# Where the value rows are summed and who makes the one-hot rows: 88 groups instead of 64 in the first part of a PEER stage

## The chip, the cores and the metric

The kernel runs on one core of a Trainium2 chip. The metric is the device time of one execution in microseconds, the median over several runs. The core has a matrix engine (TensorE, PE in the profile), VectorE (DVE), ScalarE (ACT), GpSimd (POOL), SyncE (SP, which issues most transfers) and 16 DMA engines. Each engine works through its own instructions in order; engines wait for each other at semaphores.

## The reference

One layer of a diffusion backbone, all float32, for nine tiles of 128 tokens (one of context, eight of latent tokens), 1024 features. After a token mixer the layer adds a PEER block:

```python
q = (xb @ wq).reshape(T, PEER_HEADS, PEER_DQ)          # 8 heads, 256 wide
s1 = einsum('thd,kd->thk', q[..., :half], k1); s2 = einsum(... q[..., half:], k2)   # 128 keys each
v1, i1 = top_k(s1, 16); v2, i2 = top_k(s2, 16)
vs, flat = top_k(v1[..., :, None] + v2[..., None, :], 16)   # 16 of 256 pairs
e = i1[flat // 16] * 128 + i2[flat % 16]                    # 16 of 16384 experts
gate = softmax(vs)
a = einsum('td,thkd->thk', xb, u_tab[e])
out = einsum('thk,thkd->td', gate * gelu(a), v_tab[e])
```

So each token has 8 x 16 = 128 picks: a row of u is multiplied with the token, and a row of v is added with the resulting weight. x += gate2 * out and a norm follow.

## The kernel before

The last stage, `peer_stage`, serves the eight latent tiles (numbered 0 to 7 here) in two ways.

**Gathered tiles** (0, 4, 5, 6, 7; `GATHERED`). For each of the 128 picks POOL gathers a "row" by an indirect DMA (line 1782): for 128 tokens the expert's u and v, 8 KB each, 1 MB in all, into a ring of seven slots. Two rows are a group, 64 groups a tile. `dot_row` (line 2171) is VectorE's product of u with the tokens, ScalarE makes the gelu (1967), VectorE the weight (`weigh`, 2178). The v half is added in one of two ways. In the *first part*, ScalarE makes a diagonal matrix from each weight (2007) and PE adds the row by a matmul with it (`value_row`, 1858). In the *second part*, VectorE adds it with a multiply-add (`add_row`, 2187). A slot is free again when the row's v has been added; POOL waits for that (1779, 1781).

**Dense tiles** (1, 2, 3; `DENSE`). Their picks are turned into a full weight matrix of 384 tokens by 16384 experts. For four tokens at a time (a *batch*, 96 in all) VectorE compares a row of the numbers 0 to 127 with the picks: a plain one-hot row for the first key (2202) and one times the gate for the second (2204), four of each per batch in `spread_picks`. PE multiplies them (`make_gates`, 1849), and ScalarE copies the result to a staging buffer (`keep_gates`, 1980); eight batches fill a part, which SP writes to HBM in 2 MB (`store_part`). Then the tiles go through all 128 *blocks* of 128 experts: PE multiplies a u block with the tokens (`first_product`, 1900), ScalarE makes the gelu (2023), VectorE multiplies with the gates (`weigh_block`, 2216), PE multiplies with the v block (`second_product`, 1912). SP loads a u and a v block of 512 KB each for a block and 768 KB of gates for every fourth; u and v have two slots each.

**Order.** The first loop runs over the 64 groups of tile 0. Beside them stand the mixer's remaining tiles (groups 0 to 34), the *choices* of experts, one per head and tile (`choose_halves`, `choose_sums`, `choose_experts` on VectorE; query and score on PE, lines 1801 and 1810; their copies at 1934 and 1940 and the softmax's exp at 1944 on ScalarE), 35 of 64, and the batches: three or four per group in groups 36 to 60. Groups 36 to 41 have a choice as well. The second loop runs over the 256 groups of tiles 4 to 7, q = 0 to 255, with the other 29 choices, one per eight groups, and the 128 blocks, one per 15/8 groups, from q = 4 (`block_at`). The order of each engine's instructions is written out by these loops, for each engine by itself, and is the same list of groups, batches and blocks on all of them. In the first loop ScalarE does for a group: the gelu, the copies of a choice, the first batch's gate copy, two diagonals, the other gate copies, the exp of a choice:

```python
gelu_rows(g)
for c in choices_of(g): ... take_scores(c + 1); take_query(c + 2)
for batch in batches[:1]: keep_gates(batch)
act.wait_ge(*weighed.at(g + 1))
...  # two diagonals
for batch in batches[1:]: keep_gates(batch)
for c in choices_of(g): soften(c)
```

Staging uses two places: one over the mixer's vectors (`second_place`), one over the mixer's output weights (`first_place`).

## Time and profile before

| what | value |
|---|---|
| median of 3 runs | 3332.81 us (3329.82 to 3337.16) |
| profiled execution, own time | 3334.54 us |
| its span, first to last instruction | 3332.8 us |
| busy: PE, VectorE, ScalarE, POOL | 2803.0, 2843.7, 718.2, 1088.1 us |
| mean granted TensorE clock | 0.931 |
| DMA in all | 1121.59 MB, mean 337 GB/s |
| HBM read, written | 1072.57 MB, 46.71 MB |

Times inside the execution count from the span's start. A busy time of a group of instructions is the union of their records. Records of one engine overlap slightly, so that the pitch from start to start is shorter than a record's length. The waits name the engine whose event ended last. "DMA share" is the mean busy share of the 16 DMA engines.

### The profile page before, as it was taken

The numbers are of one execution on the slowest core, as the hardware profiler recorded it, in microseconds if no ns is written. First come the engines' busy times: TensorE is split into PE (matmuls) and PEld (weight loads), VectorE is DVE, ScalarE is ACT, GpSimd is POOL, SyncE is SP. The second block draws the span as 40 slices with busy tenths as digits, with TensorE's granted clock in tenths as the row PEclk, the third lists the DMA queues.
The fourth block names the chain that finished last, engine by engine and source line by source line (L and its number), as shares of the span: only waits on it lengthen the run. The fifth ranks groups of instructions, "written<-read, shape, count | busy, mean of one in ns | idle before, by whom it ended". The sixth has DMA issues, their size and how long they took to land.

```text
span 3332.8 us, 34530 instructions
## 1 busy us (share of the span) xinstructions
PE 2803.0 (84%) x10869; PEld 1626.4 (49%) x10869; DVE 2843.7 (85%) x6462; ACT 718.2 (22%) x1559; POOL 1088.1 (33%) x929
## 2 busy tenths in 40 slices
PE   6998999985888885884999898998989989999870
PEld 5864444443555554552555444544445545554430
DVE  3667888875888888997799999989899999998999
ACT  2312322311333333552011111110111111111101
POOL 0003565541111210223334334343433333434343
PEclk8998999987999998897999999999999999999995
DMA  9645998887665664799999999999999999999997
GB/s 401 228 159 218 352 365 312 290 298 270 230 222 219 244 221 166 265 326 361 369 399 414 407 409 395 408 400 400 396 402 407 412 414 403 400 415 401 394 398 271
DMA packets 272214, 1121.59 MB, mean 337 GB/s; under 512 B 24032, under 2 KB 96288, under 8 KB 188576
## 3 DMA queue, kind: packets, MB, share of 16 engines
q0 software_dynamic: 129024, 805.36, 61.5%
q1 hardware_dynamic: 143008, 314.01, 25.5%
q8 instruction: 88, 1.44, 0.2%
q14 instruction: 94, 0.77, 0.1%
HBM read 1072.57 MB, written 46.71 MB: 336 GB/s over the span
## 4 chain that ended last, share of the span: by engine, by line
DVE 37%; PE 12%; DMA 12%; DVEq 11%; issue 4%; ACT 1%; SPq 0%; POOL 0%; ACTq 0%; POOLq 0%
DVE late_vectors L2187 14%; DMA room<-in_uv,room 10%; DVEq L2185 8%; DVE room L2171 8%; PE banks L1801 4%; PE banks L1858 4%; PE banks L1819 3%; DVE hT_then_w_out L2204 3%; DVE hT_then_w_out L2202 2%; DMA scratch_gates<-hT_then_w_out 1%; DVE work L2090 1%; DVE work L2094 1%; DVE picked L2100 1%; DVE ind L2053 1%; DVE ind L2061 1%
## 5 line engine op out<-in xcount | busy, mean ns | idle before, releaser
L1782 POOL DMA_INDIRECT room<-in_uv,room x640 | 828.7, 1295 | 1729.6 <-DVE late_vectors L2187 1042.3
L1900 PE MATMUL banks<-hT_then_w_out 128*128 128x384 f32 x2048 | 725.8, 510 | 138.0 <-DMA hT_then_w_out<-in_u_turned 123.1
L2187 DVE SCALAR_TENSOR_TENSOR late_vectors<-room,wt,late_vectors 128x1024 f32<-128x1024 f32 x508 | 652.5, 1284 | 48.7 <-issue 2.2
L1900 PEld LDWEIGHTS banks<-hT_then_w_out 128*128 128x128 f32 x2048 | 400.0, 200 | 445.7 <-DMA hT_then_w_out<-in_u_turned 156.5
L2171 DVE CUSTOM_DVE_ANT_0 room<-room,h 128x1024 f32<-128x1024 f32 x384 | 463.5, 1219 | 40.0 <-DMA room<-in_uv,room 37.6
L1912 PE MATMUL banks<-hT_then_w_out 128*128 128x512 f32 x1024 | 460.7, 592 | 0.0
L1967 ACT ACTIVATE gelu<-dot 128x2 f32<-128x2 f32 x320 | 65.0, 203 | 1353.2 <-DVE dot L2171 1352.7
L1135 PE MATMUL banks<-hT_then_w_out,w 128*128 128x512 f32 x736 | 332.5, 611 | 9.5 <-ACT seen L1267 3.5
L2171 DVE CUSTOM_DVE_ANT_0 room<-room,next_h 128x1024 f32<-128x1024 f32 x256 | 312.1, 1219 | 31.4 <-DMA room<-in_uv,room 29.5
L1912 PEld LDWEIGHTS banks<-hT_then_w_out 128*128 128x128 f32 x1024 | 195.2, 191 | 246.7 <-issue 246.7
L1123 POOL DMA_INDIRECT room<-in_uv,cexpert x252 | 239.9, 952 | 167.3 <-DVE acc L1353 84.9
L1858 PE MATMUL banks<-room 128*128 128x512 f32 x512 | 258.7, 644 | 39.3 <-ACT room L2007 39.3
L1801 PE MATMUL banks<-h2T,wq 128*128 128x128 f32 x2048 | 250.7, 283 | 32.7 <-ACT sc L1940 23.3
L1801 PEld LDWEIGHTS banks<-h2T,wq 128*128 128x128 f32 x2048 | 248.2, 199 | 59.1 <-issue 50.7
L1912 PE MATMUL acc<-hT_then_w_out 128*128 128x512 f32 x512 | 247.7, 607 | 32.4 <-DVE hT_then_w_out L2216 32.4
L1135 PEld LDWEIGHTS banks<-hT_then_w_out,w 128*128 128x128 f32 x736 | 142.6, 196 | 188.9 <-issue 188.9
L1346 DVE CUSTOM_DVE_ANT_0 room<-room,acc 128x1024 f32<-128x1024 f32 x128 | 149.7, 1217 | 22.8 <-DMA room<-in_uv,cexpert 21.1
L1353 DVE SCALAR_TENSOR_TENSOR acc<-room,acc 128x1024 f32<-128x1024 f32 x121 | 155.8, 1288 | 15.4 <-DMA room<-in_uv,cexpert 5.5
L1858 PEld LDWEIGHTS banks<-room 128*128 128x128 f32 x512 | 98.9, 208 | 139.8 <-issue 139.1
L1912 PEld LDWEIGHTS acc<-hT_then_w_out 128*128 128x128 f32 x512 | 96.3, 192 | 136.9 <-issue 62.7
L2204 DVE TENSOR_SCALAR hT_then_w_out<-room,hT_then_w_out 128x128 f32<-128x128 f32 x384 | 132.1, 344 | 0.0
L1819 PE MATMUL banks<-hT_then_w_out,next_h 128*128 128x512 f32 x224 | 102.2, 605 | 19.1 <-DMA next_h<-scratch_cat 19.1
(359 smaller groups left out, 2985.5 us busy)
## 6 DMA issues: line engine op xcount, KB each, us to landing
hT_then_w_out<-in_u_turned SPq DMA_DIRECT2D x128, 512.0 KB, 11.5
hT_then_w_out<-in_uv SPq DMA_DIRECT2D x128, 512.0 KB, 8.1
w<-in_w_in SPq DMA_DIRECT2D x49, 512.0 KB, 6.5
room<-in_w_ada SPq DMA_DIRECT2D x12, 2048.0 KB, 17.4
late_vectors<-scratch_gates SPq DMA_DIRECT2D x32, 768.0 KB, 15.2
scratch_gates<-late_vectors SPq DMA_DIRECT2D x6, 2048.0 KB, 15.8
scratch_gates<-hT_then_w_out SPq DMA_DIRECT2D x6, 2048.0 KB, 16.5
room<-in_uv,room POOLq DMA_INDIRECT x640, 10.4
```

Source lines behind the costliest of these rows:

```text
L1123: nc.gpsimd.indirect_dma_start(out=ring[k % RS], out_offset=None, in_=t["uv_rows"], in_offset=bass.IndirectOffsetOnAxis(ap=s["cexpert"][:, ...
L1135: last = nc.tensor.matmul(reg(name)[:, a:b], w[:, PROJ[name], k, :], hT[:, k, P + a:P + b], start=(k == 0), stop=(k == KC - 1))
L1782: nc.gpsimd.indirect_dma_start(out=uv[:, row % RING, :], out_offset=None, in_=t["uv"], in_offset=bass.IndirectOffsetOnAxis(ap=expert[:, j ...
L1801: last = nc.tensor.matmul(ps_q[:, half, :], wq[:, k, (2 * h + half) * P:(2 * h + half + 1) * P], h2T[:, k, :], start=(k == 0), stop=(k == ...
L1819: last = nc.tensor.matmul(mix[:, a * BANK:(a + 1) * BANK], cat[:, k, :], wo[:, k, a * BANK:(a + 1) * BANK], start=(k == 0), stop=(k == KC ...
L1858: last = nc.tensor.matmul(acc0[:, a * BANK:(a + 1) * BANK], diag[:, k % DIAG, :], uv[:, k % RING, D + a * BANK:D + (a + 1) * BANK], start= ...
L1900: last = nc.tensor.matmul(ps_a, u_ring[:, b % 2, k, :], dense_h[:, k, :], start=(k == 0), stop=(k == KC - 1))
L1912: last = nc.tensor.matmul(y_sum[i][:, a * BANK:(a + 1) * BANK], acted[:, b % 2, i * P:(i + 1) * P], v_ring[:, b % 2, a * BANK:(a + 1) * BA ...
L2171: return nc.vector.tensor_tensor_reduce(out=uv[:, row % RING, 0:D], in0=uv[:, row % RING, 0:D], in1=of[:], scale=1.0, scalar=0.0, op0=ALU. ...
L2185: dve.drain()
L2187: nc.vector.scalar_tensor_tensor(out=sums, in0=value, scalar=weight, in1=sums, op0=ALU.mult, op1=ALU.add).then_inc(added.sem, 1)
L2204: last = nc.vector.tensor_scalar(onehot_rows[:, rows % 4, 0, k], names, turned_picks[:, i, 0, one], turned_picks[:, i, 2, one], ALU.is_equ ...
```

## The change

The first loop takes 24 more groups: the first 24 of tile 4, whose v rows PE now adds too, in other PSUM banks (`acc1`). At row 176 VectorE takes PE's sum over and goes on as before. The later loop keeps its 256 group numbers and starts at q = 24. Choices are 37 in the first loop: up to group 35 as before, then at groups 37, 39, 41, 50, 58, 66, 74 and 82. The 96 batches are spread over groups 36 to 82, 64 of them up to group 64: two in most groups, three in six, one in four. Blocks run from q = 30, one per 27/16 groups, to q = 244.

The plain one-hot rows move to ScalarE (`spread_columns`): the absolute difference of the numbers and the pick, then Relu(1 - that). PE waits for both halves of a batch. The two staging places swap; SP stores the first tile's y and loads the next h2 and x1 between the gate stores, and gates and u blocks wait for the stores of their own place only.

```diff
@@ -1489,7 +1489,10 @@
     LAST = (len(GATHERED) - 1) * T_GROUPS
-    EARLY_CHOICES = (NT - 1 - 4) * PH + 3
+    BESIDE = 24
+    FIRST_GROUPS = T_GROUPS + BESIDE
+    FIRST_ROWS = FIRST_GROUPS * GROUP
+    EARLY_CHOICES = 4 * PH + 5
     CHOICES = (NT - 1) * PH
@@ -1502,27 +1505,31 @@
-    early = [g for g in range(T_GROUPS) if not mixed_at(g)][:EARLY_CHOICES]
+    early = [g for g in range(36) if not mixed_at(g)]
+    early += [37, 39, 41, 50, 58, 66, 74, 82]
     def choices_of(g):
         return [early.index(g)] if g in early else []
+    def batches_until(g):
+        if g < 36:
+            return 0
+        if g <= 64:
+            return (g - 35) * 64 // 29
+        return min(BATCHES, 64 + (g - 64) * 32 // 18)
+
     def batches_of(g):
-        if g < 36 or g > 60:
-            return []
-        if g < 40:
-            return list(range(3 * (g - 36), 3 * (g - 35)))
-        return list(range(4 * (g - 37), 4 * (g - 36)))
-
-    TURN_PICKS = (35, 37, 44)
+        return list(range(batches_until(g - 1), batches_until(g)))
+
+    TURN_PICKS = (34, 36, 64)
     def block_at(b):
-        return 4 + (b * 15) // 8
+        return BESIDE + 6 + (b * 27) // 16
     def choice_at(c):
-        return 12 + (T_GROUPS // PH) * (c - EARLY_CHOICES)
+        return BESIDE + 8 + (T_GROUPS // PH) * (c - EARLY_CHOICES)
@@ -1574,8 +1581,8 @@
-        stage = [second_place[:, 0:4 * D].rearrange("p (e t) -> p e t", t=PART),
-                 first_place[:, 0:4 * D].rearrange("p (e t) -> p e t", t=PART)]
+        stage = [first_place[:, 0:4 * D].rearrange("p (e t) -> p e t", t=PART),
+                 second_place[:, 0:4 * D].rearrange("p (e t) -> p e t", t=PART)]
         onehot_rows = first_place[:, 4 * D:6 * D].rearrange("p (b s k n) -> p b s k n", b=4, s=2, k=HALF)
@@ -1712,12 +1721,16 @@
                     store_part(part)
-                for s in range(2):
-                    sp.wait_ge(*stage_out[s].at(16 * (PARTS // 2)))
+                    if part == 8:
+                        store_y(GATHERED[0] + 1, 2)
+                        load_h2(2)
+                    if part == 9:
+                        load_x1(1)
                 sp.wait_ge(*gates_made.at(2 * BATCHES))
                 for i, n in enumerate(DENSE):
                     sp.dma_start(dense_h[:, :, i * P:(i + 1) * P], t["h2T"][n]).then_inc(dense_in.sem, 16)
-                finished = [blocks_until(j * T_GROUPS + 2) + 1 for j in range(len(GATHERED) - 1)]
+                sp.wait_ge(*stage_out[0].at(16 * (PARTS // 2)))
+                finished = {blocks_until(j * T_GROUPS + 2) + 1: j for j in range(1, len(GATHERED) - 1)}
                 used = {query_before(PH * n - 1) + 2: n for n in (5, 6, 7)}
@@ -1725,6 +1738,8 @@
                         load = b // PER_LOAD
+                        if load == 0:
+                            sp.wait_ge(*stage_out[1].at(16 * (PARTS // 2)))
                         if load >= 2:
@@ -1775,10 +1790,10 @@
                             before = row - RING
-                            if before < PICKS:
+                            if before < FIRST_ROWS:
                                 pool.wait_ge(*summed.at(before + 1))
                             else:
-                                pool.wait_ge(*added.at(before - PICKS + 1))
+                                pool.wait_ge(*added.at(before - FIRST_ROWS + 1))
                         nc.gpsimd.indirect_dma_start(
@@ -1844,6 +1859,7 @@
                         pe.wait_ge(*rows_ready.at(rows + 1))
+                        pe.wait_ge(*columns_ready.at(rows + 1))
                         for k in range(HALF):
@@ -1854,10 +1870,13 @@
                     pe.wait_ge(*diagonal.at(k + 1))
+                    total = acc1 if k >= PICKS else acc0
+                    if k == PICKS:
+                        pe.wait_ge(*h2T_ready.at(NT - 1))
                     for a in range(2):
-                        last = nc.tensor.matmul(acc0[:, a * BANK:(a + 1) * BANK], diag[:, k % DIAG, :],
+                        last = nc.tensor.matmul(total[:, a * BANK:(a + 1) * BANK], diag[:, k % DIAG, :],
                                                 uv[:, k % RING, D + a * BANK:D + (a + 1) * BANK],
-                                                start=(k == 0), stop=(k == PICKS - 1))
+                                                start=(k % PICKS == 0), stop=(k in (PICKS - 1, FIRST_ROWS - 1)))
                     last.then_inc(summed.sem, 1)
@@ -1866,7 +1885,7 @@
                 query(1)
-                for g in range(T_GROUPS):
+                for g in range(FIRST_GROUPS):
                     for c in choices_of(g):
@@ -1906,7 +1925,7 @@
                         pe.wait_ge(*acc_read.at(2))
-                        pe.wait_ge(*h2T_ready.at(NT - 1))
+                        pe.wait_ge(*added.at(1))
                     for i in range(ND):
@@ -1970,6 +1989,24 @@
+                def spread_columns(batch):
+                    i, first = divmod(batch * BATCH, P)
+                    if batch == 0:
+                        act.wait_ge(*names_ready.at(1))
+                    if first == 0:
+                        act.wait_ge(*picks_ready.at(i + 1))
+                    if batch >= 2:
+                        act.wait_ge(*gates_made.at(2 * batch - 2))
+                    for k in range(BATCH):
+                        half, place = divmod(k, HALF)
+                        one = slice(first + k, first + k + 1)
+                        nc.scalar.activation(onehot_rows[:, (2 * batch + half) % 4, 1, place], names, ACT.Abs, scale=-1.0,
+                                             bias=turned_picks[:, i, 1, one])
+                    act.drain()
+                    for half in range(2):
+                        one_hot = onehot_rows[:, (2 * batch + half) % 4, 1]
+                        nc.scalar.activation(one_hot, one_hot, ACT.Relu, scale=-1.0, bias=1.0).then_inc(columns_ready.sem, 1)
+
                 def keep_gates(batch):
@@ -1986,9 +2023,11 @@
                 take_query(1)
-                for g in range(T_GROUPS):
+                for g in range(FIRST_GROUPS):
                     for n in mixed_at(g):
                         root_next(n)
+                    if g == T_GROUPS + 2:
+                        root_last(1)
                     gelu_rows(g)
@@ -1998,6 +2037,8 @@
                     batches = batches_of(g)
+                    for batch in batches[:2]:
+                        spread_columns(batch)
                     for batch in batches[:1]:
@@ -2006,7 +2047,10 @@
                                              scale=wt[:, g % 4, k % GROUP:k % GROUP + 1]).then_inc(diagonal.sem, 1)
-                    for batch in batches[1:]:
+                    for batch in batches[1:2]:
+                        keep_gates(batch)
+                    for batch in batches[2:]:
+                        spread_columns(batch)
                         keep_gates(batch)
@@ -2022,7 +2066,7 @@
-                for q in range(LAST):
+                for q in range(BESIDE, LAST):
                     gelu_rows(T_GROUPS + q)
@@ -2183,7 +2227,13 @@
                     dve.drain()
-                    if row % PICKS:
+                    if row == FIRST_ROWS:
+                        for i in range(2):
+                            dve.wait_ge(*stage_out[i].at(16 * (PARTS // 2)))
+                        dve.wait_ge(*summed.at(FIRST_ROWS))
+                        nc.vector.scalar_tensor_tensor(out=sums, in0=value, scalar=weight, in1=acc1, op0=ALU.mult,
+                                                       op1=ALU.add).then_inc(added.sem, 1)
+                    elif row % PICKS:
                         nc.vector.scalar_tensor_tensor(out=sums, in0=value, scalar=weight, in1=sums, op0=ALU.mult,
@@ -2199,8 +2249,6 @@
                             one = slice(first + half * HALF + k, first + half * HALF + k + 1)
-                            nc.vector.tensor_scalar(onehot_rows[:, rows % 4, 1, k], names, turned_picks[:, i, 1, one],
-                                                    None, ALU.is_equal)
                             last = nc.vector.tensor_scalar(onehot_rows[:, rows % 4, 0, k], names,
@@ -2227,11 +2275,20 @@
                 dve.drain()
-                for g in range(T_GROUPS):
+                for g in range(FIRST_GROUPS):
                     for n in mixed_at(g):
                         residual(n)
-                    dot_row(2 * g, h2)
-                    dot_row(2 * g + 1, h2).then_inc(dotted.sem, 1)
+                    if g == T_GROUPS:
+                        dve.wait_ge(*h2_in[1].at(16))
+                    dot_row(2 * g, h2_of[g // T_GROUPS])
+                    dot_row(2 * g + 1, h2_of[g // T_GROUPS]).then_inc(dotted.sem, 1)
+                    if g == T_GROUPS + 1:
+                        dve.wait_ge(*summed.at(PICKS))
+                        dve.wait_ge(*x1_in.at(16))
+                        dve.wait_ge(*gate2_in.at(32))
+                        finish_sums(acc0, x1[:], acc0)
+                    if g == T_GROUPS + 3:
+                        finish_norm(1, x1[:])
                     if g == 0:
@@ -2261,31 +2318,24 @@
-                for q in range(LAST + 1):
+                for q in range(BESIDE, LAST + 1):
                     j, g = divmod(q, T_GROUPS)
                     group = T_GROUPS + q
                     if q < LAST:
                         if g == 0:
                             dve.wait_ge(*h2_in[(j + 1) % 2].at(16 * (j // 2 + 1)))
                         dot_row(2 * group, h2_of[(j + 1) % 2])
-                    if q:
+                    if q > BESIDE:
                         weigh(group - 1)
-                        if q == 1:
-                            dve.wait_ge(*stage_out[0].at(16 * (PARTS // 2)))
                         add_row(2 * group - 2)
                     if q < LAST:
                         dot_row(2 * group + 1, h2_of[(j + 1) % 2]).then_inc(dotted.sem, 1)
-                    if q:
+                    if q > BESIDE:
                         add_row(2 * group - 1)
                     if g == 0:
                         dve.drain()
                         dve.wait_ge(*x1_in.at(16 * (j + 1)))
-                        if q == 0:
-                            dve.wait_ge(*summed.at(PICKS))
-                            dve.wait_ge(*gate2_in.at(32))
-                            finish_sums(acc0, x1[:], acc0)
-                        else:
-                            finish_sums(sums, x1[:], sums)
+                        finish_sums(sums, x1[:], sums)
                     if g == 2:
```

Left out are the declarations of the new semaphore and of `acc1`, and the bookkeeping of which block number a store or load of a tile follows.

## Rows read from the trace of the kernel before

**Rows 1.** Stages; columns are busy PE, PEld, DVE, ACT, POOL; PEclk, DMA share, GB/s.
```profile
1231.00:1306.00 75.00, 53.34 (x290) 42.19 (x289) 64.15 (x257) 31.68 (x51) 9.73 (x10) 0.89 0.50 170
1345.00:1538.50 193.50, 166.16 (x778) 111.26 (x779) 190.30 (x720) 97.56 (x145) 45.49 (x41) 0.95 0.92 312
1601.00:3235.80 1634.80, 1486.44 (x4583) 804.95 (x4581) 1489.48 (x2850) 212.11 (x546) 639.65 (x474) 0.97 1.00 404
3235.80:3332.80 97.00, 5.42 (x12) 2.20 (x12) 88.34 (x124) 12.44 (x24) 32.97 (x22) 0.55 0.75 292
```

**Rows 2.** Stretches of line 2171 alone (dots, two records each): busy DVE, PEclk, DMA.
```profile
1231.00:1538.50 307.50, 66.30 (x112) 0.91 0.77 261
...
1231.00:1306.00 75.00, 9.48 (x16) 0.89 0.50 170
```

**Rows 3.** Waits from 1601.0 to 3235.8 us: total, times, longest.
```profile
PE banks L1900 <- DMA hT_then_w_out<-in_u_turned: 78.8, 38, 6.0
...
DVE room L2171 <- DMA room<-in_uv,room: 52.5, 61, 1.7
...
PE acc L1912 <- DVE hT_then_w_out L2216: 30.1, 17, 4.0
PE banks L1810 <- ACT qs L1934: 23.6, 11, 3.4
```

**Rows 4.** Line 2216, a block's weighing: ns min/median/max, first and last start.
```profile
L2216 DVE TENSOR_TENSOR hT_then_w_out<-hT_then_w_out,late_vectors x128: 550/551/560, 1594.7 to 3235.8; 128x384 f32<-128x384 f32 x128
```

**Rows 5.** Timeline of VectorE in a batch: start, duration.
```profile
1357.27 0.28 DVE L2202 TENSOR_SCALAR hT_then_w_out<-room,hT_then_w_out 128x128 f32<-128x128 f32 x1
1357.46 0.34 DVE L2204 TENSOR_SCALAR hT_then_w_out<-room,hT_then_w_out 128x128 f32<-128x128 f32 x1
1357.72 0.28 DVE L2202 TENSOR_SCALAR hT_then_w_out<-room,hT_then_w_out 128x128 f32<-128x128 f32 x1
```

**Rows 6.** Timeline of ScalarE in the mixer: Relu with bias, Exp, scaled copy.
```profile
287.28 2.17 ACT L1267 ACTIVATE seen<-banks,cols 128x128 f32<-128x128 f32 x8 [0.28 <-PE banks L1178]
289.53 1.06 ACT L1271 ACTIVATE seen<-seen 128x1024 f32<-128x1024 f32 x1
290.65 1.57 ACT L1275 ACTIVATE room<-room,seen 128x128 f32<-128x128 f32 x5
```

**Rows 7.** Timeline of ScalarE in group 37, with a choice; idle time in brackets.
```profile
1251.47 0.20 ACT L1967 ACTIVATE gelu<-dot 128x2 f32<-128x2 f32 x1 [0.58 <-DVE dot L2171]
1253.35 0.37 ACT L1940 COPY sc<-banks 128x256 f32<-128x256 f32 x1 [1.67 <-DVE work L2054]
1260.25 0.37 ACT L1934 COPY qs<-banks 128x256 f32<-128x256 f32 x1 [6.53 <-PE banks L1801]
...
1262.00 0.68 ACT L2007 ACTIVATE room<-ident,wt 128x128 f32<-128x128 f32 x2
...
1265.42 1.04 ACT L1980 COPY late_vectors<-acc 128x512 f32<-128x512 f32 x1 [1.80 <-PE acc L1849]
1266.48 1.28 ACT L1944 ACT_TABLE_LOAD   x1
```

**Rows 8.** Timeline of PE in the second part: a query, then products.
```profile
2375.03 3.73 PE L1801 MATMUL banks<-h2T,wq 128*128 128x128 f32 x32
...
2402.43 1.88 PE L1912 MATMUL acc<-hT_then_w_out 128*128 128x512 f32 x4
...
2407.58 5.32 PE L1900 MATMUL banks<-hT_then_w_out 128*128 128x384 f32 x16
2412.74 1.88 PE L1912 MATMUL acc<-hT_then_w_out 128*128 128x512 f32 x4
```

**Rows 9.** Timeline of VectorE over one group of the second part.
```profile
2499.21 1.22 DVE L2171 CUSTOM_DVE_ANT_0 room<-room,next_h 128x1024 f32<-128x1024 f32 x1
...
2504.33 0.55 DVE L2216 TENSOR_TENSOR hT_then_w_out<-hT_then_w_out,late_vectors 128x384 f32<-128x384 f32 x1
```

**Rows 10.** DMA issues of the u blocks: KB each, median us to landing.
```profile
hT_then_w_out<-in_u_turned SPq DMA_DIRECT2D x128, 512.0 KB, 11.5
```

6 lines of the change are left out of this document (4 added, 2 removed).

## The prediction, made before the change ran

> **What bounds the kernel now.** Four stretches are told apart by the table of stages and by the counts of row dot products [rows 1, 2]. The first 1231.0 us hold everything up to group 35 of the first part; the change leaves their order alone apart from one transpose moved by a group, so they stay at 1231. Groups 36 to 63 take 307.5 us (112 records of line 2171, four to a group). From 1345.0 on, when each group holds four batches of the weight matrix, VectorE is busy 190.3 of 193.5 us: it is the limit there, while the DMA engines stand at a share of 0.92, and at only 0.50 in the choice groups just before. So the first part has room on the DMA side.
>
> From 1601.0 to 3235.8 the picture turns: the DMA share is 1.00 at 404 GB/s, PE is busy 1486.4 and VectorE 1489.5 of 1634.8 us. The waits of this stretch [rows 3] show who is late: VectorE stood 52.5 us for gathered rows, PE 78.8 us for the u blocks, both for DMA. The 128 block weighings run from 1594.7 to 3235.8 [rows 4], so a block takes 1641.1 / 127 = 12.92 us. The bytes agree: 1.875 groups of 2.097 MB, and 1.245 MB of u, v and a quarter of a gate load, are 5.177 MB, or 401 GB/s. **The second part is at DMA's pace, with VectorE and PE close behind.** After the last weighing 97.0 us of VectorE work remain, with PE busy for 5.4 of them.
>
> **The change, part by part.**
>
> *One-hot rows.* VectorE now does both compares of a pick in 0.45 us (starts 1357.27, 1357.46, 1357.72): 0.19 for the plain one, 0.26 for the weighted one [rows 5]. The plain one goes: 384 x 0.19 = 73 us off VectorE.
>
> ScalarE gets, for a batch, four Abs of 128x128 with a bias by partition, a drain, and two Relu of 128x256 in place. The trace shows neither in this form. The nearest are a Relu with the same operands from PSUM, eight in 2.17 us, and a scaled copy within SBUF, five in 1.57 us; with the 0.39 us of a single one the latter gives a pitch of 0.295 [rows 6]. The drain between the first two rows leaves 0.08 us. A copy of 128x256 takes 0.37 us [rows 7], the Exp of 128x1024 here 1.06; nearest the copy I take 0.42 for such a Relu, 0.33 + 0.42 for two that overlap. Sum: 4 x 0.295 + 0.09 + 0.08 + 0.75 = 2.10 us. If nothing overlapped it would be 2.5; a gain is excluded, since these are instructions added to an engine that works in order, but all of it may lie beside waits, at no cost. With the copy of the gate matrix, 1.04 [rows 7], about 1.0 of it in its queue, a batch costs ScalarE 3.1 us, against 1.03 on VectorE.
>
> *Groups 36 to 87.* The 96 batches are spread over groups 36 to 82, eight choices stand among them, and 24 groups of the second gathered tile follow the first tile's. VectorE needs 52 x 2.4 (two dots and a weighing) + 96 x 1.03 + at most 11 for each choice (the 75 us window of rows 1 and 2 holds four choice groups of 18.8, with 2.4 of dots and three batches of 1.8 in each): some 312 us. ScalarE needs more:
> - 96 batches x 3.1 = 298;
> - 52 groups x 0.9 (gelu 0.2, two diagonals 0.68) = 47;
> - eight choice groups. There ScalarE has ahead of its batches the copy of the scores, which came 1.9 us after the gelu, and the copy of the query, for which it stood 6.53 us waiting on PE [rows 7]. That query ran after PE had idled, at a granted clock of 0.89 of 2.4 GHz in the window [rows 1]; the same 32 matmuls take 3.73 in the second part [rows 8]. With PE busier I take 3.9 of wait. With 1.7 for the scores, 0.74 of copies, 0.5 of exp and two table loads of 1.28: 9.4 each, 75 together (96 with the slow query);
> - two waits for transposed picks, 3.5 each, one square root with its loads, 3, and six groups of three batches, in which the third waits for its matmuls, 1.1 each: 17;
> - groups 83 to 87 have no batch and run as fast as rows arrive: some 14 above ScalarE's own time.
>
> That is 451, say **450 us**. DMA has 109 MB of rows and 25 MB of gate stores, with loads 137 MB; at the 340 GB/s of this mix (170 GB/s at a share of 0.50) that is 402 us, beside it. So ScalarE's queue replaces VectorE as the limit. PE's new wait for the plain rows stands ahead of the group's value rows, and these wait for the diagonals too, which stand behind two spreads and a gate copy on ScalarE; behind them wait the ring slots and POOL's next gather. I keep 400 as the lower end and 490 (slow queries, no overlap) as the upper one.
>
> A table switch costs here what its record says: the load at 1266.48 starts 0.02 us after the copy before it ended [rows 7]. The Trainium skill, "ScalarE: Activation LUTs", section "What ACT_TABLE_LOAD costs", adds a drain of about 1.38 us to each switch; by it, as an estimate, the sixteen switches would cost 22 us more and the sum below would be 3366. No such gap is in the row, so the sum goes without.
>
> *Stage swap, stores, transition.* Buffers change places, and SP stores the first tile's y and loads the next h2 and x1 between gate stores 8 and 10: three transfers of 512 KB (about 4 us of DMA, in the 137 MB). SP waits there for the first tile's norm, which VectorE makes in group 67, as store 8 falls due at batch 72, near group 69; so nothing. Were it late, gate stores 9 to 11 would stand behind it, and ScalarE's copies behind those. In the first row added by VectorE a wait for PE's sums and both stores is new; behind it stand the dots and the POOL slots. The batches end some seven groups earlier, so 0 to 5 us, and I take nothing. PE's first u block now lands while groups 83 to 93 run; from group 88 to the first weighing seven groups of 5.12 us [rows 9] are 36; DMA has about 47 us of work then, partly before. I take **40**. The old transition took 56.2 us (1538.5 to 1594.7).
>
> *Blocks.* A block now has 1.6875 groups: 4.784 MB, at the measured pace 12.92 x 4.784 / 5.177 = 11.94 us for DMA. VectorE: 12.92 less its 52.5 us of waits is 12.51, less 0.1875 x 5.12 is 11.55. PE: its busy time is 1486.4 / 127 = 11.70, and 30.1 + 23.6 us of waits for VectorE and ScalarE [rows 3] add 0.42: 12.12. By starts alone it is less: 5.16 and 5.15 for a block's products [rows 8], 27 x 4.1 / 128 = 0.87 for queries and scores: 11.2. So PE lies between 11.2 and 12.1, DMA at 11.94. I take **12.1**, nearer to PE as it has really run in this stretch, with its waits: 127 x 12.1 = 1537 us. The fetch of u is no limit yet: u(b) is issued when block b-3 is done, lands 11.5 us later [rows 10], and its first product and the second product of b-1 follow, 10.3: 21.8 us for two blocks.
>
> *Tail.* Blocks end at group 244 in place of 242 of the later loop: 97.0 less two groups, **86**.
>
> **Sum:** 1231 + 450 + 40 + 1537 + 86 = 3344 us of span, against 3332.8; the profiled execution's own time was 3334.5, 1.7 above its span and 1.7 above the median, so 3344 stands for the median too. That is 0.3% slower: the DMA time that the first part could have hidden is given back by ScalarE's queue and by PE.
>
> **Rivals.**
> 1. *DMA paces the blocks, not PE.* PE's surplus over 11.2 is stalls and slow clock that vanish when it is busier. For it: a granted clock of 0.97 still leaves some; against: its waits for VectorE and ScalarE grow as blocks come closer. Price: 127 x 0.16 = 21 us, so 3323. This ends on the faster side, from a block of 12.0 us down.
> 2. *ScalarE's queue hides.* If choices overlap with batches, groups 36 to 87 come down to DMA's 402: 3296 with blocks of 12.1. For it: VectorE and PE have slack there; against: the queue is in order and its sum alone is 450.
> 3. *Both parts at DMA's pace:* 1231 + 402 + 40 + 1516 + 86 = 3275. The Trainium skill, "Perfetto Trace Analysis", section "Identifying the Most-Contended Engine", advises interleaving regimes whose busiest engine differs; by that rule this would be the outcome. The trace agrees on the regimes (share 0.50 to 0.92, then 1.00) but not on free ScalarE time.
> 4. *The u loop stalls.* If landings grow to 15 us, two blocks take 25.3: 12.6 a block, 3407. For it: PE already waits 38 times for u; against: DMA would then be less crowded.
>
> That the moved groups stay where they were can't be: the loop bounds are constants.
>
> **Chances.** Forecast 0.46 (3329 to 3360), rival 1 0.20, rival 2 0.12, rival 3 0.10, rival 4 0.12. A measurement of this kernel tells about 0.2% from no change, so "same" is 3326 to 3339: 0.12 of the forecast and 0.07 of rival 1, 0.19. Faster: 0.13 + 0.12 + 0.10 = 0.35. Slower: 0.34 + 0.12 = 0.46. Cases of both signs are likely; the forecast's own range is 3329 to 3360. The range for 8 in 10 goes from 3280 (leaving out most of rival 3) to 3395 (leaving out rival 4's upper end).
>
> **What would show it.** Right: dots of group 88 start near 1681; between 1245 and 1600 ScalarE's busy time per group is some 7 us and VectorE waits for gelu, not the reverse; DMA share there 0.85 to 0.95; weighings 12.1 us apart from about 1721; PE's clock near 1.0 with few waits for u. Wrong: group 88 before 1655 (rival 2), weighings at 11.95 with PE waiting for u as before (rival 1), or VectorE waiting for ScalarE's block gelus throughout (rival 4).

## The result, and the profile after the change

The median of 4 runs is 3356.55 us (3350.09 to 3359.46) beside 3333.48 us for the kernel before in the same session (4 runs, 3329.82 to 3337.16). The ratio is 1.0067, with a 95% interval of 1.0053 to 1.0081: slower by 0.7%. The forecast was 3344 in a range from 3280 to 3395, with "slower" as the likeliest sign. The profiled execution took 3350.09 us, with a span of 3348.4 us; it is the shortest of the four, so its terms are some 6 us below the median.

The table of stages of the kernel after, cut at the same events as [rows 1] (columns: length, then busy time and records of PE, PEld, DVE, ACT and POOL, granted clock, DMA share, GB/s). The first row is groups 36 to 87, the second an inner part of it, then the start of the blocks, the 127 block periods and the tail:

```profile
1228.00:1666.00 438.00, 344.71 (x1412) 215.16 (x1413) 304.90 (x939) 338.67 (x884) 110.36 (x104) 0.91 0.85 308
1240.00:1600.00 360.00, 283.11 (x1208) 182.60 (x1207) 250.53 (x773) 287.65 (x751) 82.52 (x80) 0.91 0.83 298
1665.80:1725.00 59.20, 16.23 (x60) 9.90 (x58) 33.05 (x47) 2.01 (x10) 22.69 (x14) 0.60 0.94 374
1725.00:3262.40 1537.40, 1442.70 (x4492) 782.12 (x4492) 1359.84 (x2616) 204.60 (x512) 584.02 (x427) 0.99 0.99 397
3262.40:3348.40 86.00, 7.49 (x12) 2.97 (x12) 78.69 (x112) 12.03 (x22) 27.37 (x18) 0.54 0.71 270
```

The first dot of a group and the block weighings give the borders. The weighings of the 128 blocks, in the view of one source line, answer to [rows 4]:

```profile
L2264 DVE TENSOR_TENSOR hT_then_w_out<-hT_then_w_out,late_vectors x128: 550/551/634, 1725.0 to 3262.4; 128x384 f32<-128x384 f32 x128
```

Group 36 starts at 1227.9, group 88 at 1665.8, the first weighing at 1725.0, the last at 3262.4, and the span ends at 3348.4. Term by term beside the sum of the prediction:

| term | predicted | after |
|---|---|---|
| up to group 36 | 1231 | 1227.9 |
| groups 36 to 87 | 450 | 437.9 |
| group 88 to the first weighing | 40 | 59.2 |
| 127 block periods | 1537 | 1537.4 (12.11 each) |
| after the last weighing | 86 | 85.9 |
| span | 3344 | 3348.4 |

So the second part did get shorter: 1537.4 us for the blocks in place of 1641.1 [rows 4], and 11 us less tail. All of that, 115 us, and some more went into the stretch from group 36 to the first weighing: 497.1 us in place of 363.7 (1231.0 to 1594.7). The question for the runs is why that stretch takes 497 us when the DMA share of its first 438 us is only 0.85, and whether a block has to take 12.11.

The waits from 1228.0 to 1666.0 (who, for whom, total, times, longest) show the limit of the first stretch:

```profile
DVE wt L2222 <- ACT gelu L1986: 43.6, 35, 3.7
DVE room L2215 <- DMA room<-in_uv,room: 31.3, 20, 4.2
...
PE banks L1865 <- ACT hT_then_w_out L2008: 29.7, 24, 2.7
...
PE acc L1865 <- ACT hT_then_w_out L2008: 23.7, 25, 4.4
```

VectorE stands at the weighing (line 2222) for ScalarE's gelu, and PE stands twice, before each half of a batch, for ScalarE's Relu (line 2008). ScalarE's own timeline over one group with two batches shows why:

```profile
1405.84 0.20 ACT L1986 ACTIVATE gelu<-dot 128x2 f32<-128x2 f32 x1
1405.92 1.27 ACT L2003 ACTIVATE hT_then_w_out<-room,hT_then_w_out 128x128 f32<-128x128 f32 x4
1407.26 0.72 ACT L2008 ACTIVATE hT_then_w_out<-hT_then_w_out 128x256 f32<-128x256 f32 x2
1407.89 1.26 ACT L2003 ACTIVATE hT_then_w_out<-room,hT_then_w_out 128x128 f32<-128x128 f32 x4
1409.22 0.72 ACT L2008 ACTIVATE hT_then_w_out<-hT_then_w_out 128x256 f32<-128x256 f32 x2
1409.85 1.05 ACT L2017 COPY hT_then_w_out<-acc 128x512 f32<-128x512 f32 x1
1410.69 0.68 ACT L2048 ACTIVATE room<-ident,wt 128x128 f32<-128x128 f32 x2
1411.27 1.03 ACT L2017 COPY late_vectors<-banks 128x512 f32<-128x512 f32 x1
1412.10 0.20 ACT L1986 ACTIVATE gelu<-dot 128x2 f32<-128x2 f32 x1
```

No line has a wait in brackets: from gelu to gelu ScalarE works 6.26 us without a gap. A batch's one-hot rows take 1.97 us of it (1405.92 to 1407.89), its gate copy 0.84. VectorE's work for the same group is 2.4 + 2 x 1.03 = 4.5 us.

For the blocks, the waits from 1725.0 to 3262.4 answer to [rows 3]:

```profile
PE banks L1919 <- DMA hT_then_w_out<-in_u_turned: 86.7, 51, 6.2
DVE hT_then_w_out L2264 <- ACT hT_then_w_out L2067: 77.8, 22, 20.9
...
DVE room L2215 <- DMA room<-in_uv,room: 39.0, 46, 1.7
...
PE acc L1931 <- DVE hT_then_w_out L2264: 2.4, 3, 1.1
```

PE still stands for u, 86.7 us in place of 78.8. It hardly stands for VectorE any more, 2.4 us here, and not at all for the copy of a query. (The 20.9 in the second row is the first block's and belongs to the start.)

Last, the start of the blocks. The DMA issues on SP's queue from 1630 on (start, length of the issue), and PE's first product of a block with the wait ahead of it, both from the timeline of the kernel after:

```profile
1636.44 0.37 SPq L1687 DMA_DIRECT2D scratch_gates<-late_vectors  x1
1636.86 40.82 SPq L1731 DMA_DIRECT2D hT_then_w_out<-scratch_h2T  x3
1677.73 19.53 SPq L1738 DMA_DIRECT2D hT_then_w_out<-in_u_turned  x1
...
1717.06 7.37 PE L1919 MATMUL banks<-hT_then_w_out 128*128 128x384 f32 x16 [42.85 <-DMA hT_then_w_out<-in_u_turned]
```

The three transfers of the dense tiles' transposed tokens (512 KB each, line 1731), right behind the last gate store, keep SP for 40.8 us, the first u block's issue takes 19.5 more, and PE stands 42.85 us. In the kernel before the same three issues took 10 us in all. The lists of DMA issues (KB each, median us from issue to landing), first from 1560 to 1600 of the kernel before:

```profile
hT_then_w_out<-scratch_h2T SPq DMA_DIRECT2D x3, 512.0 KB, 13.6
```

and from 1630 to 1730 of the kernel after:

```profile
hT_then_w_out<-scratch_h2T SPq DMA_DIRECT2D x3, 512.0 KB, 50.1
```

Those loads are written as 512-byte pieces (for each feature chunk, 128 tokens of a tile). In the kernel before, VectorE stood at the first weighing for most of the time that they took, no ring slot came free, and from 1571.6 on POOL issued no gather for 25.6 us, as its timeline shows (idle time in brackets):

```profile
1571.61 0.94 POOL L1782 DMA_INDIRECT room<-in_uv,room  x1 [0.85 <-DVE late_vectors L2187]
1598.14 1.68 POOL L1782 DMA_INDIRECT room<-in_uv,room  x1 [25.60 <-DVE late_vectors L2187]
```

After the change they run beside the gathers. The DMA queues from 1637 to 1682 of the kernel after (packets, MB, share of the 16 engines; q0 carries the gathers, q1 SP's transfers):

```profile
q0 software_dynamic: 2035, 14.84, 80.9%
q1 hardware_dynamic: 6077, 3.09, 22.9%
```

In 45 us SP's queue moved 3.09 MB in three times as many packets as the gathers' queue needed for 14.84 MB.

### The profile page after: what moved, and what is told of

Its sections match the earlier page's. It is cut to its first block, busy times and chain, and to the rows that moved or that the text cites. A ratio compares the mean times of both kernels' runs of the same rounds, so it can differ in the third digit from the quotient of the medians.

```text
span 3348.4 us, 35326 instructions
## 1 busy us (share of the span) xinstructions
PE 2863.3 (86%) x11061; PEld 1650.3 (49%) x11061; DVE 2718.7 (81%) x6030; ACT 900.6 (27%) x2183; POOL 1083.8 (32%) x929
## 4 chain that ended last, share of the span: by engine, by line
PE 40%; DMA 16%; DVE 7%; ACT 7%; DVEq 3%; issue 2%; SPq 2%; ACTq 1%; POOL 0%; POOLq 0%
DMA hT_then_w_out<-in_u_turned 13%; PE banks L1919 12%; PE banks L1931 8%; PE banks L1816 6%; PE banks L1877 5%; PE acc L1931 4%; PE banks L1834 3%; DVE late_vectors L2237 3%; ACT hT_then_w_out L2003 2%; DVEq L2229 2%; DMA room<-in_uv,room 1%; SPq L1731 1%; DMA scratch_gates<-hT_then_w_out 1%; DVE room L2215 1%; ACT hT_then_w_out L2017 1%
## 5 line engine op out<-in xcount | busy, mean ns | idle before, releaser
L1919 PE MATMUL banks<-hT_then_w_out 128*128 128x384 f32 x2048 | 702.7, 497 | 129.9 <-DMA hT_then_w_out<-in_u_turned 129.6
L2237 DVE SCALAR_TENSOR_TENSOR late_vectors<-room,wt,late_vectors 128x1024 f32<-128x1024 f32 x460 | 590.8, 1284 | 44.0 <-issue 1.8
L1919 PEld LDWEIGHTS banks<-hT_then_w_out 128*128 128x128 f32 x2048 | 388.3, 194 | 429.3 <-DMA hT_then_w_out<-in_u_turned 174.9
L2215 DVE CUSTOM_DVE_ANT_0 room<-room,h 128x1024 f32<-128x1024 f32 x384 | 463.8, 1219 | 34.7 <-DMA room<-in_uv,room 32.7
L1877 PE MATMUL banks<-room 128*128 128x512 f32 x704 | 355.0, 650 | 65.7 <-ACT room L2048 65.4
L1931 PEld LDWEIGHTS banks<-hT_then_w_out 128*128 128x128 f32 x1024 | 194.8, 190 | 245.7 <-issue 245.7
L1877 PEld LDWEIGHTS banks<-room 128*128 128x128 f32 x704 | 139.8, 210 | 223.2 <-issue 223.2
L2067 ACT ACTIVATE hT_then_w_out<-banks 128x384 f32<-128x384 f32 x128 | 62.9, 491 | 596.7 <-PE banks L1919 596.6
L2252 DVE TENSOR_SCALAR hT_then_w_out<-room,hT_then_w_out 128x128 f32<-128x128 f32 x384 | 107.7, 353 | 47.6 <-PE banks L1865 24.1
## 6 DMA issues: line engine op xcount, KB each, us to landing
hT_then_w_out<-in_u_turned SPq DMA_DIRECT2D x128, 512.0 KB, 11.3
```

The source lines that it names most:

```text
L1877: last = nc.tensor.matmul(total[:, a * BANK:(a + 1) * BANK], diag[:, k % DIAG, :], uv[:, k % RING, D + a * BANK:D + (a + 1) * BANK], start ...
L1919: last = nc.tensor.matmul(ps_a, u_ring[:, b % 2, k, :], dense_h[:, k, :], start=(k == 0), stop=(k == KC - 1))
L1931: last = nc.tensor.matmul(y_sum[i][:, a * BANK:(a + 1) * BANK], acted[:, b % 2, i * P:(i + 1) * P], v_ring[:, b % 2, a * BANK:(a + 1) * BA ...
L2215: return nc.vector.tensor_tensor_reduce(out=uv[:, row % RING, 0:D], in0=uv[:, row % RING, 0:D], in1=of[:], scale=1.0, scalar=0.0, op0=ALU. ...
L2237: nc.vector.scalar_tensor_tensor(out=sums, in0=value, scalar=weight, in1=sums, op0=ALU.mult, op1=ALU.add).then_inc(added.sem, 1)
L2252: last = nc.vector.tensor_scalar(onehot_rows[:, rows % 4, 0, k], names, turned_picks[:, i, 0, one], turned_picks[:, i, 2, one], ALU.is_equ ...
```

## The experiments

Three causes were put to the test, each against the rival that its part owes its time to something else: that ScalarE's queue costs groups 36 to 87 their time; that the late start of the blocks comes from the small pieces of three loads; and that the blocks are held at 12.11 us by when u is asked for. Each is one edit, made alone, and two of them were also made to the kernel before. The segments of the runs of the changed kernel, in us, from the same five events in one profiled execution each:

| kernel | up to group 36 | groups 36 to 87 | start of blocks | block period | tail | span |
|---|---|---|---|---|---|---|
| after | 1227.9 | 437.9 | 59.2 | 12.11 | 85.9 | 3348.4 |
| e1: larger pieces | 1236.3 | 439.2 | 45.0 | 12.11 | 85.9 | 3344.7 |
| e2: u asked for first | 1227.6 | 436.5 | 60.1 | 11.88 | 85.9 | 3319.2 |
| e3: e1 and e2 | 1227.1 | 444.9 | 43.2 | 11.84 | 85.9 | 3304.9 |
| e4: plain rows on VectorE | 1236.8 | 412.1 | 58.3 | 12.07 | 85.9 | 3326.2 |
| e7: all three | 1230.3 | 413.2 | 44.9 | 11.89 | 85.9 | 3284.8 |

No edit touches the first column: its 10 us are the scatter of single executions, and a difference of medians is read with that in mind. The change itself has only the four runs above; "below the change" sets the median of other runs, made later, beside theirs. The kernel before ran each time, with medians of 3333.48, 3334.07 and 3333.87 us.

### e1: the dense tiles' tokens in larger pieces

```diff
-        dense_h = first_place[:, 4 * D:4 * D + ND * D].rearrange("p (k n) -> p k n", k=KC)
+        dense_h = first_place[:, 4 * D:4 * D + ND * D].rearrange("p (i k n) -> p i k n", i=ND, k=KC)
...
-                    sp.dma_start(dense_h[:, :, i * P:(i + 1) * P], t["h2T"][n]).then_inc(dense_in.sem, 16)
+                    sp.dma_start(dense_h[:, i], t["h2T"][n]).then_inc(dense_in.sem, 16)
...
-                        last = nc.tensor.matmul(ps_a, u_ring[:, b % 2, k, :], dense_h[:, k, :], start=(k == 0),
+                        last = nc.tensor.matmul(ps_a, u_ring[:, b % 2, k, :], dense_h[:, :, k, :], start=(k == 0),
```

A tile's 4 KB per partition then lie in one piece.

> The changed kernel with the three dense tiles kept tile by tile in SBUF, so that their loads have pieces of 4 KB instead of 512 B (nothing else differs). Theory A (the first u block is late because the dense loads, in 512-byte pieces, creep beside the gathers: they landed at 1680.9, 1700.8 and 1715.8 us, the u block behind them at 1717.0): the loads land within 15 us of the last gate store, block 0 is weighed about 40 us after the dots of group 88 instead of 59.2, and the run is some 17 to 20 us faster than the changed kernel (3356.6), so 3337 to 3340. Rival (the last gate store in 512-byte pieces, landed at 1661, is what holds the queue): the start of the blocks moves by under 6 us.

Measured: 3339.64 us (12 runs), ratio to before 1.0022 (1.0009 to 1.0034), 16.9 us below the change as made. The list of DMA issues from 1640 to 1730 of e1:

```profile
hT_then_w_out<-scratch_h2T SPq DMA_DIRECT2D x3, 512.0 KB, 24.8
```

Landing takes 24.8 in place of 50.1 us (theory A had said within 15), and the start of the blocks 45.0 in place of 59.2 (theory A: about 40). The same bytes, on the same queue at the same point, in pieces eight times as long: the size of the pieces was the cause of 14 of the 19 us by which the prediction's 40 was short. The rest is no longer u's. In e1 PE took the first u block at 1693.25, and VectorE did not stand for the weighing at 1720.5: it came there late, since its own seven groups before it waited for gathered rows, as the waits from 1675.5 to 1720.5 of e1 show:

```profile
DVE room L2215 <- DMA room<-in_uv,room: 12.9, 10, 2.1
```

PE's matmul that now reads the tokens in three stretches of 128 costs nothing visible: the 16 matmuls of a block take 5.33 us in both kernels (median of blocks 5 to 127), and the block period is 12.113 beside 12.106.

### e2: u asked for ahead of the v of the block before

```diff
-                for b in range(BLOCKS):
-                    if b >= 2:
-                        sp.wait_ge(*a_done.at(b - 1))
-                    sp.dma_start(u_ring[:, b % 2], t["u_turned"][b]).then_inc(u_in[b % 2].sem, 16)
+                for step in range(BLOCKS + 1):
+                    if step < BLOCKS:
+                        b = step
+                        if b >= 2:
+                            sp.wait_ge(*a_done.at(b - 1))
+                        sp.dma_start(u_ring[:, b % 2], t["u_turned"][b]).then_inc(u_in[b % 2].sem, 16)
+                    if step == 0:
+                        continue
+                    b = step - 1
...
```

The lines that load the gates and v of b follow unchanged. SP's queue works in order. As written, u(b) stands behind v(b-1), and that one waits until the second product of block b-3 has read its slot. The slot of u(b) is free earlier, when the first product of b-2 is done.

> The changed kernel with one change of order on SP: the u load of block b is issued before the v load of block b-1, so it no longer stands behind the wait for the second product of block b-3. Theory B (the block period of 12.11 us is set by u loads that are issued late; PE stood 86.7 us for them, DMA share 0.99 at 397 GB/s): PE's waits for u fall under 50 us and the period falls to 11.8 to 11.95, so 20 to 40 us less: 3316 to 3337. Rival (DMA itself is the limit at 4.784 MB a block, 11.94 us, or its queues only trade places): the period stays at 12.0 to 12.15 and the time within 10 us of 3356.

Measured: 3320.95 us (7 runs), ratio to before 0.9964 (0.9952 to 0.9977), 35.6 us below the change. The window of the 127 periods of e2, in the columns of the table of stages:

```profile
1724.20:3233.30 1509.10, 1447.91 (x4492) 789.68 (x4492) 1361.32 (x2616) 202.34 (x512) 567.61 (x427) 0.98 1.00 405
```

and one of its waits:

```profile
DVE room L2220 <- DMA room<-in_uv,room: 63.2, 75, 1.7
```

PE's wait for u is gone from the list, the DMA share goes from 0.99 to 1.00 and its rate from 397 to 405 GB/s, and a block takes 1509.1 / 127 = 11.88 us. VectorE's wait for gathered rows grows from 39.0 to 63.2 us: now the transfers themselves are the limit. SP's own waits in the kernel after show what held u, in the same stretch of blocks:

```profile
SPq L1749 <- PE banks L1931: 1390.2, 126, 17.9
```

Line 1749 is the load of v; in all 126 blocks SP stood there for a second product, and never at u's own wait. (In the kernel before it stood there as well, 1491.6 us in 126 blocks; what that cost there is the question of e5.) In e2 the two waits share the time:

```profile
SPq L1740 <- PE banks L1924: 730.6, 125, 13.1
SPq L1754 <- PE banks L1936: 647.3, 126, 12.5
```

A u block also lands sooner after its issue, in 8.0 us by the median in place of 11.3: in the kernel after it is issued 0.4 us behind a v block of the same size, in e2 some 5 us away from the nearest v block.

### e3: both

The edits of e1 and e2 together.

> Both edits of the two runs before. If A and B hold, their gains add, as they are at different places: 3297 to 3320, below the kernel before. If only A holds: 3337 to 3345. If neither: 3350 to 3360.

Measured: 3309.54 us (6 runs), ratio 0.9935 (0.9921 to 0.9949). 47.0 us below the change, where e1 and e2 alone gave 16.9 + 35.6 = 52.5. The start takes 43.2 and a period 11.84: the two are separate places and add up, within the scatter. (Groups 36 to 87, which neither edit touches, took 444.9 us in this execution, 7 more than in the change.)

### e4: the plain one-hot rows back on VectorE

```diff
-                        pe.wait_ge(*columns_ready.at(rows + 1))
...
-                    for batch in batches[:2]:
-                        spread_columns(batch)
...
-                        spread_columns(batch)
...
+                            nc.vector.tensor_scalar(onehot_rows[:, rows % 4, 1, k], names, turned_picks[:, i, 1, one],
+                                                    None, ALU.is_equal)
```

This is the change without its second half: 24 more groups in the first part and the batches spread over groups 36 to 82, but VectorE does both compares.

> The changed kernel with the plain one-hot rows back on VectorE (the half of the change on ScalarE undone; groups, choices, blocks as changed). Theory C (ScalarE's queue set the pace of groups 36 to 82 at 6.26 us for a group of two batches, against 2.4 + 3.6 + 0.1 = 6.1 on VectorE with both compares): the half on ScalarE brings next to nothing; groups 36 to 87 take 420 to 440 us instead of 437.9 and the time is 3338 to 3358. Rival (ScalarE's help is what makes room for the batches beside 24 more groups): those groups take 470 to 500 us, the time is 3390 to 3420.

Measured: 3327.58 us (12 runs), ratio to before 0.9984 (0.9971 to 0.9997). That is lower than both theories had put it (3338 to 3358 and 3390 to 3420): 29.0 us below the change. The inner window of groups 36 to 87 of e4, to be held against the second row of the table of stages after:

```profile
1240.00:1600.00 360.00, 291.40 (x1294) 187.88 (x1293) 332.83 (x1198) 147.58 (x269) 94.92 (x88) 0.91 0.89 319
```

In the same 360 us more is done (1294 matmul records in place of 1208, 88 of POOL's in place of 80, a DMA share of 0.89 in place of 0.83). ScalarE is busy 147.6 in place of 287.7 us, VectorE 332.8 in place of 250.5. The sums are as good as level for a group of two batches: VectorE takes 6.02 us for one in this run (from the weighing at 1418.84 to that at 1424.86) against ScalarE's 6.26 in the change. So with two batches to a group the move replaces a limit of 6.0 by one of 6.3. What it costs lies elsewhere, as the two traces show when each group is counted from its first dot to that of the next. The eight groups with a choice and the eight right behind them take 192.8 us in the change and 178.6 in e4; the four other groups of three batches (45, 55, 60, 64) take 41.2 and 32.7; the 32 groups that are left take 203.9 and 200.8. So 22.7 of the 25.8 us between 437.9 and 412.1 lie in 20 of the 52 groups, those in which ScalarE's in-order queue had a choice or a third batch to serve. The half of the change that moves groups is worth some 6 us of gain by itself (3327.58 beside 3334.07); the half that moves the compares costs 29 by the medians, 26 by the stage.

### e5: u first, in the kernel before

The edit of e2, made to the kernel before. It tells whether the order of u and v was a fault all along or became one.

> The kernel before with the same reorder of u ahead of the v of the block before. Theory B says that late u loads became a limit only when blocks came 1.6875 groups apart; before, PE had slack and 5.177 MB a block held the period at 12.92 us. Then the period stays at 12.85 to 12.95 and the time within 8 us of 3334. Rival (the order on SP cost time in the kernel before too, so that its gain has nothing to do with the change): the period falls by the 0.2 us it fell by in the changed kernel and the time by 25 us or more.

Measured: 3328.50 us (12 runs), ratio 0.9988 (0.9975 to 1.0002), so no difference that is clear of the noise. The weighings of e5:

```profile
L2221 DVE TENSOR_TENSOR hT_then_w_out<-hT_then_w_out,late_vectors x128: 548/551/560, 1594.4 to 3229.0; 128x384 f32<-128x384 f32 x128
```

1634.6 / 127 = 12.87 us, against 12.92. PE's 78.8 us of waits for u [rows 3] are gone from the list here too, and almost no time with them: other waits took their place. The longest of PE's is

```profile
PE acc L1917 <- DVE hT_then_w_out L2221: 67.7, 37, 4.4
```

It was 30.1 before. With the DMA engines at a share of 1.00 in both, PE simply waits elsewhere. The same edit is worth 0.05 us a block there and 0.23 after the change.

### e6: the plain one-hot rows on ScalarE, in the kernel before

The second half of the change alone: `spread_columns`, its calls, PE's wait and the removed compare, with groups and batches as they were (four batches in a group).

```diff
+                        pe.wait_ge(*columns_ready.at(rows + 1))
...
+                    for batch in batches[:2]:
+                        spread_columns(batch)
...
-                    for batch in batches[1:]:
+                    for batch in batches[1:2]:
+                        keep_gates(batch)
+                    for batch in batches[2:]:
+                        spread_columns(batch)
                         keep_gates(batch)
...
-                            nc.vector.tensor_scalar(onehot_rows[:, rows % 4, 1, k], names, turned_picks[:, i, 1, one],
-                                                    None, ALU.is_equal)
```

> The kernel before with the ScalarE half of the change alone (plain one-hot rows there, 64 groups, batches and choices as before). Theory C: a group of four batches costs ScalarE 0.2 + 2 x 2.0 + 0.84 + 0.68 + 0.84 and two more batches of 2.0 + 1.0 of wait + 0.84 each, about 14 us, against 9.6 us with VectorE as the limit; over the 19 such groups without a choice 80 to 90 us more, so 3410 to 3430. Rival (ScalarE's half frees VectorE, and only the batches' new spacing hurt): the groups take 8 to 9.6 us and the time is 3320 to 3334.

Measured: 3432.86 us (5 runs), ratio 1.0295 (1.0274 to 1.0316), just above theory C's range. The 99 us are all in the first part: the first weighing comes at 1696.5 in place of 1594.7, while a block period (12.92) and the tail (97.1) are those of the kernel before. ScalarE's timeline over one group of four batches in e6, from gelu to gelu, in brackets what it stood for:

```profile
1412.33 0.20 ACT L1969 ACTIVATE gelu<-dot 128x2 f32<-128x2 f32 x1
...
1426.17 1.02 ACT L2000 COPY late_vectors<-acc 128x512 f32<-128x512 f32 x1 [1.00 <-PE acc L1851]
1426.99 0.20 ACT L1969 ACTIVATE gelu<-dot 128x2 f32<-128x2 f32 x1
```

14.66 us, where a group of four took 9.6 before: four batches of 2.8, and from the third on the batch's copy comes right behind its own Relu and stands 1.00 us for its matmuls. The compares that ScalarE took over are 4 x 0.19 = 0.76 us for a batch on VectorE [rows 5], and 1.97 on ScalarE.

### e7: all three edits

The edits of e1, e2 and e4 together: 24 more groups in the first part, plain rows on VectorE, larger pieces, u first.

> The changed kernel with all three edits: dense tiles kept tile by tile, u ahead of v, plain one-hot rows back on VectorE. The three theories name three places, so the gains add: 17 (start of blocks), 30 (period) and 28 us (groups 36 to 87) off 3356.6 are 3281, range 3272 to 3292, 1.6% below the kernel before. If the one-hot rows and the u loads drew on the same slack, it stays above 3295.

Measured: 3286.51 us (5 runs), ratio to before 0.9857 (0.9839 to 0.9876). That is 1.4% faster than the kernel before, and 70.0 us below the change as made. Alone the three edits gave 16.9 + 35.6 + 29.0 = 81.5 by the medians; each of these differences holds the scatter of the change's four runs. The stages of e7, in the columns of the first table:

```profile
1230.30:1643.50 413.20, 332.00 (x1412) 208.55 (x1413) 371.38 (x1323) 166.72 (x309) 109.00 (x104) 0.92 0.90 328
1643.50:1688.40 44.90, 20.53 (x71) 12.77 (x70) 32.53 (x46) 2.34 (x10) 16.98 (x13) 0.72 1.02 419
1688.40:3198.90 1510.50, 1440.80 (x4482) 783.34 (x4480) 1361.05 (x2618) 201.30 (x510) 568.49 (x428) 0.98 1.00 406
3198.90:3284.80 85.90, 8.03 (x12) 3.15 (x12) 78.60 (x112) 12.03 (x22) 27.38 (x18) 0.54 0.69 266
```

Each stage shows its edit's effect beside the others': 413.2, 44.9 and 11.89. By these three stages the edits give 24.7 + 14.3 + 26.9 = 65.9 us here and gave 25.8 + 14.2 + 28.3 = 68.3 alone (e4, e1, e2), so they do add up. From 1643.5 to 3198.9 the DMA engines are full. Between group 36 and the last weighing only the first row has room left, at a share of 0.90 with VectorE busy 371.4 of 413.2 us.

## Why the prediction was right, and where its steps were not

**The sign and the size.** One large step held: ScalarE's queue did take VectorE's place in groups 36 to 87 (437.9 against the 450 of the sum and the 402 of DMA). The other, 1537.4 us for the blocks against 1537, came out by luck, as its working was wrong (below). That the sum missed the profiled span by only 4 us is luck too: 12 too much for groups 36 to 87 and 19 too little for the start of the blocks stand against each other. Of the things to look for, two appear as written: VectorE waits for gelu and not the reverse, and weighings come 12.1 us apart. The DMA share from 1240 to 1600 is 0.83, just under the band from 0.85 to 0.95. ScalarE's busy time from 1240 to 1600 is 287.7 us, 6.7 a group at the mean pace of 8.4, near the 7 that were named. Group 88 starts at 1665.8 rather than near 1681. "PE's clock near 1.0 with few waits for u" was half right: the clock is 0.99, the waits for u are the longest on PE.

**One-hot rows, "a batch costs ScalarE 3.1 us".** It is 1.97 + 0.84 = 2.81. The bounds, 2.10 for the rows when all overlaps and 2.5 when nothing does, were high at both ends: the four Abs and the drain came as worked out (1.27 and 0.07), but the two Relu hold the queue for 0.63 and not 0.75, until the next batch's first Abs starts. The gate copy's cost in the queue is 0.84, since the next instruction starts before its record ends; I had read 1.0. 96 x 0.29 = 28 us less than the 298 of that step. The rest of the queue came out longer, so that the term as a whole missed by only 12. The eight groups right behind a choice took 70.0 us in the trace, where the step's own costs give 55 (8 x 0.9 + 15 x 3.1 + 1.1); it had nothing for what a choice leaves behind in the queue.

**Groups 36 to 87, "So ScalarE's queue replaces VectorE as the limit".** Shown by e4 and e6. What the working did not draw from its own numbers: 52 x 2.4 + 96 x 1.03 is VectorE's cost with the compares gone; with them kept it is 73 more, 385 with all choices, still below the 450 of ScalarE's queue. The step weighed the change against the kernel before and never the two halves against each other. e4 measures that: 412.1 us.

**Table load, without a drain.** The choice of the trace's row over the 22 us was right. ScalarE's timeline of the kernel after, in a group with a choice:

```profile
1448.40 1.05 ACT L2017 COPY hT_then_w_out<-acc 128x512 f32<-128x512 f32 x1 [0.17 <-PE acc L1865]
1449.46 1.28 ACT L1963 ACT_TABLE_LOAD   x1
1450.76 0.31 ACT L1963 ACTIVATE ex<-best,neg_best 128x16 f32<-128x16 f32 x1
```

The load starts 0.01 us after the copy's end and the exp 0.02 after the load's; all 20 loads between 1228 and 1666 us start within 0.02 us of the end of the instruction before. The 1.38 us of drain that the Trainium skill, "ScalarE: Activation LUTs", section "What ACT_TABLE_LOAD costs", adds to a switch are not in this trace. Abs and Relu came without loads of their own.

**Transition, "PE's first u block now lands while groups 83 to 93 run … I take 40".** This failed: 59.2. The step counted the bytes behind the batches (47 us of DMA work, "partly before") and took u to be beside the groups. It didn't look at how the three dense loads ahead of u are cut. In the kernel before they landed in 13.6 us while hardly a new gather was issued; after the change the gathers go on and hold 80.9% of the engines. VectorE itself came to the weighing 38 us after the first dot of group 88 and stood there 20.9. e1 shows that the pieces are the cause: 24.8 us to landing, 45.0 to the first weighing. The Trainium skill, "DMA: Bandwidth & Descriptors", section "Queues, rings and completion order", says that a DMA engine takes turns between its queues packet by packet, a packet there being several descriptors; by that, where the packets of both hold as many pieces, the queue with the smaller pieces gets fewer of the bytes. The direction of e1 agrees; no run here shows at what grain the turns are taken.

**Blocks, 12.1.** The number was right and its working wrong. I had put it together as PE's busy 11.70 and 0.42 of waits for VectorE and ScalarE. Measured after, per block: PE busy 1442.7 / 127 = 11.36, waits for u 86.7 / 127 = 0.68, and for VectorE as good as none. The 11.70 came from a stretch with 1.875 groups and a clock of 0.97; with the clock at 0.99 PE was faster, as rival 1 held (11.70 x 0.97 / 0.99 is 11.46, and two choices fewer stand among the blocks). The 0.42 did not carry over either. What filled the gap was PE's wait for u, of which the step said "the fetch of u is no limit yet", since the loop of two blocks needed only 21.8 us. It held the blocks at 12.11, 24.2 for two: e2 takes the fetch out of the loop and lands at 11.88, beside the 11.94 worked out for DMA. Landings did not grow as rival 4 had it (their median is 11.3 us against 11.5); the loop stalls already with these. What makes 24.2 out of 21.8 can be read from the timelines of SP and PE in the kernel after, as means over blocks 4 to 126: 0.46 us from the end of the second product of b-3 to the issue of u(b), 11.20 to its landing, 1.90 until PE takes it, 5.48 and 5.32 for the two products, which overlap by 0.14. The step had no term for the 1.90. In 52 of these 123 blocks PE took u as soon as it landed; in the other 71 PE was still busy, in 51 of them with a query or its scores, which make 190 of the 231 us. So a late u and a late PE took turns, and u alone did not set each block's pace.

**Tail, 86**: 85.9. **The stage swap and its stores, "so nothing"**: the waits of the first stretch hold one of 6.3 us, in which a gate copy of ScalarE stood for a gate store; no run takes it away, so what it cost at the end stays open.

**Rivals.** Rival 1, blocks at DMA's pace, is what the change would have been with u asked for in time: 11.88 us a block in e2 against its 11.94. That e2's 3320.95 also lies near its 3323 is luck, by the same two terms as above. Rival 2, the queue hides, is false as long as the plain rows are on ScalarE. Rival 3, both parts at DMA's pace, gave 3275; e7, with the three obstacles gone, has a span of 3284.8. There the advice of the Trainium skill that rival 3 cites, to interleave stretches whose busiest engines differ ("Perfetto Trace Analysis"; it stands in the section "Optimization Strategy", not in the one that rival 3 names, and says only that this may help), holds in this kernel's numbers. In the change as made it did not, since an in-order queue, the small pieces of three loads and one order of issue stood between the regimes.

## What to carry to other kernels

Before work is moved between engines, put the moved sum beside the receiving engine's whole queue in the same stretch, and measure each half of a two-part change alone: 0.76 us off VectorE cost 1.97 us on ScalarE, and the other half carried the gain. Look at the groups with the most in them: there the in-order queue lost nearly all of its time. When a stretch loses a load of work, go through the loops that had slack in it (here the load of u behind v's wait, worth 0.05 us a block before and 0.23 after): a wait that cost nothing under a full DMA can become a limit once the DMA has less to do. Loads that cross into a stretch with gathers of large rows should be written in large pieces, as they were worth 14 us here.

## What the runs showed of the hardware that had not been expected

- Three loads of 512 KB in 512-byte pieces took 50.1 us to land (their median) beside gathers of 8 KB rows, 24.8 in pieces of 4 KB, and 13.6 in small pieces while hardly a new gather was issued. SP itself was held meanwhile: 40.82 us for three issues and 19.53 for the next, where the issues behind them take 0.3 to 2.4 us each.
- Four Abs of 128x128 with a bias for each partition and two Relu of 128x256 take 1.97 us on ScalarE in float32, where VectorE's four compares take 0.76 [rows 5].
- A product whose moving operand lies in three stretches of 128 columns runs as fast as one with 384 in a row (5.33 us for a block's 16 matmuls in e1 and in the kernel after).
